# Attention: index parts summed in PSUM, another split of the sample count, and larger blocks counted on VectorE from phase four

**Profile.** How to read it: one execution, slowest core, us unless ns; L and a number is a source line. 1 busy time by engine, 2 the same in 40 slices (tenths; PEclk the granted TensorE clock), 3 DMA queues, 4 the chain that set the end, 5 groups by cost and what they waited for, 6 DMA issues and landing times.

```text
span 2668.7 us, 47410 instructions; the slowest of 8 cores (2650.0 to 2668.7 us)
## 1 busy us (share of the span) xinstructions
PE 2236.3 (84%) x14614; PEld 1137.5 (43%) x14844; DVE 1765.2 (66%) x3168; ACT 1221.2 (46%) x1872; POOL 552.7 (21%) x1045
## 2 busy tenths in 40 slices
PE   4985434666777789999999799898998989999999
PEld 3543312434444444444444344443444434444444
DVE  2778898878766543556666777676776764665557
ACT  1756787878877724311112544343443446111220
POOL 1542354322333300000000223222222230000000
PEclk9996655868889899999999999999999999999999
DMA  7312311333344382222233035648356363112203
GB/s 136 125 49 67 84 24 29 68 58 59 68 72 80 64 198 51 32 33 33 32 48 70 17 119 143 142 131 178 113 135 156 118 144 64 32 32 36 45 1 131
DMA packets 114898, 214.64 MB, mean 80 GB/s; under 512 B 8832, under 2 KB 47232, under 8 KB 114656
## 3 DMA queue, kind: packets, MB, share of 16 engines
q0 software_dynamic: 57536, 98.36, 22.4%
q1 hardware_dynamic: 57120, 113.23, 13.2%
HBM read 252.37 MB, written 49.17 MB: 113 GB/s over the span
## 4 chain that ended last, share of the span: by engine, by line
PE 64%; issue 10%; DVE 10%; ACT 7%; DMA 5%; POOL 3%; DVEq 0%; another core or an unknown queue 0%; ACTq 0%; POOLq 0%; SPq 0%
PE psall L1445 17%; PE psall L1471 16%; PE psall L1811 7%; PE psall L1781 3%; PE psall L1915 3%; DMA Wg<-w_ret_in 3%; PE psall L1336 2%; PE psall L388 2%; ACT junk L966 2%; PE psall L738 1%; PE psall L761 1%; ACT pT L927 1%; PE psall L739 1%; DMA Win<-w_att_in 1%; DVE junk L1138 1%
## 5 line engine op out<-in xcount | busy, mean ns | idle before, releaser
L1445 PE MATMUL psall<-HQ,W 128*128 128x512 bf16 (+1 forms) x2507 | 458.8, 342 | 3.7 <-issue 0.7
L1471 PE MATMUL psall<-W,U 128*128 128x512 bf16 (+1 forms) x2133 | 459.6, 379 | 2.3
L1565 DVE SCALAR_TENSOR_TENSOR x<-psall,nrs,x 128x512 f32<-128x512 f32 (+1 forms) x544 | 405.0, 750 | 54.6 <-PE psall L1471 3.8
L1509 ACT ACTIVATE R<-psall 128x512 bf16<-128x512 f32 (+1 forms) x320 | 161.1, 521 | 610.0 <-PE psall L1445 608.9
L1544 DVE TENSOR_TENSOR U<-R 128x512 bf16<-128x512 bf16 (+1 forms) x320 | 116.2, 378 | 334.8 <-ACT R L1509 334.8
L1445 PEld LDWEIGHTS psall<-HQ,W 128*128 128x128 bf16 x2560 | 216.7, 98 | 249.1 <-issue 9.6
L1471 PEld LDWEIGHTS psall<-W,U 128*128 128x128 bf16 (+1 forms) x2176 | 204.6, 98 | 245.4 <-issue 7.2
L1138 DVE TENSOR_SCALAR_CACHE_REDUCE junk<-acc,b_mid 128x640 bf16<-128x640 f32 (+6 forms) x168 | 237.3, 1412 | 19.3 <-DVE b_mid L1151 0.2
L966 ACT ACTIVATE junk<-acc,b_mid 128x768 bf16<-128x768 f32 (+6 forms) x168 | 228.6, 1361 | 28.8 <-POOL b_mid L1021 24.0
L761 PE MATMUL psall<-Vall,pT 128*128 128x129 bf16 x1088 | 98.9, 241 | 77.7 <-ACT pT L927 54.3
L927 ACT ACTIVATE pT<-psall 128x1024 bf16<-128x1024 f32 (+1 forms) x144 | 139.5, 972 | 46.2 <-PE psall L739 31.3
(11 more groups left out here) (292 smaller groups left out, 3604.0 us busy)
## 6 DMA issues: line engine op xcount, KB each, us to landing
stb<-st_in SPq DMA_DIRECT2D x64, 512.0 KB, 4.8
r_s<-stb SPq DMA_DIRECT2D x64, 512.0 KB, 3.6
W<-w_mlp_in POOLq DMA_DIRECT2D x16, 1024.0 KB, 14.9
W<-w_mlp_out POOLq DMA_DIRECT2D x16, 1024.0 KB, 10.7
xs<-x_p SPq DMA_DIRECT2D x16, 512.0 KB, 4.7
x<-x_p SPq DMA_DIRECT2D x16, 512.0 KB, 9.5
RT<-rot SPq DMA_DIRECT2D x16, 512.0 KB, 6.6
y_p<-x SPq DMA_DIRECT2D x16, 512.0 KB, 2.7
```

The costliest lines, as they stand in the source:

```text
L1445: last = pe.matmul(k.ps[u % 4][:, 0:n], lhsT=k.W1[w1_slot(l, fg)][:, kc, ffc * 128:(ffc + 1) * 128], rhs=k.HQ[:, kc, t0:t0 + n], start=(kc ...
L1471: return pe.matmul(k.ps[4 + (fg * 34 + c * 2 + half) % 4][out_part(c, half), :], lhsT=k.U[fg % 2][:, j, cols(c)], rhs=k.W2[fg % 3][:, j, h ...
L1509: act.activation(out=k.R[u % 2][:, 0:n], in_=k.ps[u % 4][:, 0:n], func=AF.Relu).then_inc(*E.u_r.up(l, fg, ffc, ti))
L1565: v.scalar_tensor_tensor(out=half_of(k, c, half), in0=k.ps[4 + u % 4][out_part(c, half), :], scalar=k.nrs[0:n, c:c + 1], in1=half_of(k, c, ...
```

**Starting point.**

| | before |
|---|---|
| time, median of 3 | 2670.12 us (lowest 2669.27) |
| the profiled execution | 2669.74 us, span 2668.7 us |
| busy PE, DVE, ACT, POOL | 2236.3, 1765.2, 1221.2, 552.7 us |
| first and last prompt count begin (core 0) | 219.3 and 931.9 us |
| first and last sample count begin | 331.9 and 432.1 us |
| L819 index matmul, PE | x256, 9.2 us busy, 184 ns each |
| L1035 GpSimd, waits for L1156 (DVE sample count) | 32.6 us |
| L971 (ACT sample count) waits for GpSimd's midpoint | 12.6 us |
| L1017 GpSimd, waits for L966 (ACT prompt count) | 357.0 us, 133 times |

**Computes.**

```python
def dsa_select_attend(q, qi, wi, k, v, ki, q_pos, k_pos, topk, rel_bias):
    causal = k_pos[None, :] <= q_pos[:, None]
    idx = jnp.einsum('thd,sd->ths', qi.astype(F32), ki.astype(F32))      # 4 index heads of 64
    score = jnp.einsum('th,ths->ts', wi.astype(F32), jax.nn.relu(idx))
    score = jnp.where(causal, score, -jnp.inf)
    _, sel = lax.top_k(score, topk)                                      # 256 keys for each query
    ...
    p = jax.nn.softmax(logits, axis=-1)
    o = jnp.einsum('tgrk,tkgd->tgrd', p, vs)
```

**Modification.** The samples' index product was written as 17 matmuls of 32 columns, 16 with the high and 16 with the low part of the query, in banks 6 and 7, and VectorE added the two. It is now 34 matmuls of 16 columns, each pair accumulated into the same 16 columns of bank 6, and VectorE's relu and weighting reads PSUM directly. The samples' count of 2112 columns was split 1056 on ScalarE and 1056 on VectorE; it is now 1312 and 800. In phases 4 to 7 the order in a pair is turned, so that ScalarE counts the block with 128 columns less and VectorE the larger; score and attention work of the pair follow in the turned order too.

```diff
-PAIRS = [(1, 0), (5, 4), (9, 8), (13, 12), (15, 14), (11, 10), (7, 6), (3, 2)]
+PAIRS = [(1, 0), (5, 4), (9, 8), (13, 12), (14, 15), (10, 11), (6, 7), (2, 3)]
...
-NKEY_A = NKEY_S // 2
+NKEY_A = 1312
...
         for c in range(17):
             lh = k.ITK[b % 2][:, c, :] if c < 16 else k.NTK[:]
-            last = pe.matmul(k.ps[6 + c // 16][:, c % 16 * 32:c % 16 * 32 + 32], lhsT=lh, rhs=k.QS[:, :, :, 4 * b:4 * b + 4], start=True, stop=True)
+            for part in range(2):
+                last = pe.matmul(k.ps[6][:, c * 16:c * 16 + 16], lhsT=lh, rhs=k.QS[:, part, :, 4 * b:4 * b + 4], start=(part == 0), stop=(part == 1))
         last.then_inc(*E.x_ps.up("i2", b))
...
-        pi = k.psall[:, 6 * 512:6 * 512 + 17 * 32].rearrange("p (c l x) -> p c l x", l=2, x=16)
+        pi = k.ps[6][:, 0:17 * 16].rearrange("p (c x) -> p c x", x=16)
         tmp = k.tmpI[:].rearrange("p c h t -> p c (h t)")
-        v.tensor_reduce(out=tmp, in_=pi.rearrange("p c l x -> p c x l"), axis=AX.X, op=ALU.add).then_inc(*E.x_dv.up("i2", b))
+        v.scalar_tensor_tensor(out=tmp, in0=pi, scalar=0.0, in1=k.WB[:, b, :].unsqueeze(1).to_broadcast([128, 17, 16]),
+                               op0=ALU.max, op1=ALU.mult).then_inc(*E.x_dv.up("i2", b))
         v.wait_ge(*E.x_dv("i2", b))
-        v.scalar_tensor_tensor(out=tmp, in0=tmp, scalar=0.0, in1=k.WB[:, b, :].unsqueeze(1).to_broadcast([128, 17, 16]),
-                               op0=ALU.max, op1=ALU.mult).then_inc(*ch.up())
-        v.wait_ge(*ch.now())
         v.tensor_reduce(out=k.ISa[:, :, b, :], in_=k.tmpI[:].rearrange("p c h t -> p c t h"), axis=AX.X, op=ALU.add).then_inc(*E.s_is.up(b))
```

**Estimate beforehand.** The prediction took the slower of ScalarE and VectorE, with short round trips, to bound attention's slots. Gains of 4.5, 4 and 3.5 us sum to 12 us, 2670 to 2658 us, range 2645 to 2671 us.

**Outcome.** Change in run time: -0.37%.

| | before | changed |
|---|---|---|
| time, median of all 13 executions | 2671.32 us | 2663.18 us |
| ratio of the undisturbed executions, with its 95% interval | | 0.9963 (0.9952 to 0.9974) |
| the same two kernels once more, on another occasion | 2669.33 us | 2661.18 us, ratio 0.9959 (0.9942 to 0.9975) |

The change saves 0.37%, which is (1 - 0.9963) x 2671 = 9.9 us. Executions in which the cores of one die ran at a lower clock and took longer are left out of the ratios, but not of the medians in the table. Lines of the changed kernel are one higher or one lower than those of before (L967 is the old L966, L1139 the old L1138, L1236 the old L1237).

What follows compares the result with a forecast made beforehand.

Steps and rivals of the forecast that it cites:

- First step: Sample index in attention: VectorE, bounding, loses a 722 ns reduction 16 times, 11.5 us; TensorE adds 9.2 us; 4.5 us gained.
- Second step: Sample count in attention: moving 256 columns takes 6.4 us off VectorE, adds 5.1 us to ScalarE; 4 us gained.
- Third step: Phases four to seven: ScalarE's counts 10.2 us less, VectorE's 12.8 us more; nothing won in phase four, 3.5 us after.
- The rival: Attention: VectorE's longer counts add 12.8 us, exposed doubled index matmuls 9.2 us, against 11.5 and 4 gained, giving 2677 us.

**Why the prediction was right, and where it was not.**

The forecast was 2658 us, 12 us less than 2670, in a range from 2645 to 2671 us. The kernel took 2663.18 us, 9.9 us less by the ratio. The total came near, in part by luck: one of its three terms, 4.5 us, did not exist, and the other two add up to 7.5 us, which lies low in the interval of the measured gain, 6.9 to 12.8 us.

**Main cause.** The gain is the sample count's new split and, less surely in its size, the prompt counts' new order. Both take work from the engine that the slot waits for and give it to one with idle time. Moving 256 of 2112 columns of the sample count from VectorE to ScalarE, alone, took the kernel from 2669.33 to 2662.75 us (0.9969, 0.9957 to 0.9981), of which the traces show 100.1 - 95.3 = 4.8 us between the first and the last sample count. Turning the pairs of query blocks from phase four on, so that ScalarE counts the shorter block of each, alone gave 2664.62 us (0.9984, 0.9972 to 0.9995).

**First step: TensorE adds the index parts, 4.5 us gained. Wrong; it gained nothing.** The step took VectorE, busy 87.49 of 101 us, for the one bound of the stretch. With this part alone the stretch from the first to the last index sum took 84.2 us against 83.8 us, although 722 ns had left VectorE's work for each of 16 sequences; with the whole change VectorE was busy 64.77 of 84 us in that stretch, against 75.52 us before. VectorE did lie on the chain of waits that ended last, with 6.9 to 36.5 us of some 84 on the eight cores; but a second path was just as long, as every core took 83.6 to 84.2 us whichever of the two its chain followed. With the index part alone VectorE's share of the chain is 3.3 us at most. The path that stayed is a ring through the DMA queue, ScalarE and GpSimd: an index gather of 4.4 us, ScalarE's cast, copy and count, GpSimd's midpoint, and the next gather behind it; in part it goes through TensorE, with 11.6 to 25.0 us of the chain. When GpSimd issued the gather ahead of the midpoint, on top of the whole change, the stretch fell from 84.5 to 81.3 us. The price of TensorE's doubled matmuls was real but small: with half of them left out the stretch took 82.8 us, 1.4 us less. The Trainium skill, page "Perfetto Trace Analysis", section "Identifying the Most-Contended Engine", says to optimise first the engine with the highest occupancy; this stretch disagrees, as 10.8 us of the most occupied engine's work were worth nothing, while in the stretch of the sample count, where VectorE is the most occupied too, relieving it paid.

**Second step: 6.4 us off VectorE's sample counts, of which 4 us are seen. Right.** The traces show 4.5 us with the whole change and 4.8 us with this part alone. VectorE's count fell from 1301 to 1034 ns, 1.04 ns a column, and ScalarE's grew from 1174 to 1388 ns, 0.84 ns a column. The Trainium skill, page "Vector Engine (DVE) Microarchitecture Reference", section "Measured stream behaviour on trn2", gives 1.0417 and 0.833 ns a column for the two engines; the trace agrees within 1%. ScalarE's 5.1 us more fell into the 12.3 us that it had waited for the midpoint, of which 3.5 us are left with this part alone. What it waited for lay with VectorE: GpSimd's wait for VectorE's half fell from 32.6 to 19.0 us.

**Third step: ScalarE's shorter counts from phase four on, 3.5 us. Right in direction, its size not settled.** Alone it gave 4.3 us by the ratio (1.3 to 7.5 us), and 3.5 us lies within that. With the whole change phase seven was 3.0 us shorter, more than the 0.107 x 24 = 2.6 us that left ScalarE's counts, and 2.5 us with the order turned alone: there the whole of ScalarE's saving is seen, where the prediction halved it. Phases four to six were 4.5 us shorter with the whole change and 1.9 us longer with the order turned alone, while cores of the two dies differed by 8.5 us in that stretch of the latter profile; on the faster die of each profile they took 309.9 us before, 309.3 us with the order alone and 305.0 us with the whole change. How much of the 4.5 us belongs to the order stays open.

**The rival** of the prediction, longer VectorE counts and exposed matmuls for 2677 us, did not come: VectorE's counts of up to 2346 ns fitted into its idle time, and the matmuls cost 1.4 us instead of 9.2. Those 9.2 us were the time that TensorE needed for all strings of 16 matmuls of 32 columns, taken once more for the doubled ones; measured, strings of twice as many at 16 columns kept it busy 15.7 us, 6.5 us more, and most of that was hidden.

**Behind attention** nothing was gained or given back: 1731.2 against 1732.9 us from the last mask to the end.

**What to carry to other kernels.**

Before you relieve the busiest engine, look for a second path of the same length. In the index stretch VectorE was busy 75.52 of 84 us and lay on the chain, yet 11.5 us less work bought nothing, as the path through the gather was as long; in the next stretch GpSimd waited 32.6 us for VectorE, ScalarE had idle time, and 6.4 us less work bought 4.8. Cores are a cheap test: where their chains go through different engines and the stretch lasts as long on each, two paths bound it, and both have to be shortened. In a slot that several engines share in a fixed order, follow one resource around until it comes back to itself, transfers included.

**What the runs showed of the hardware.**

- Halving the columns of a small matmul saves nearly nothing: a matmul of 32 columns took 184 ns and one of 16 columns 173 ns. All 256 of them, in 16 strings of 16, kept TensorE busy 9.2 us at 32 columns and 9.1 us at 16 columns (the run with the query's low part left out); one string took 0.58 us at 32 columns, and 0.94 us with twice as many at 16 columns. Splitting a matmul in two with the same total of columns therefore cost 0.36 us for each sequence.
- An index gather of 128 rows of 4 KB, 512 KB, took 4.4 us from issue to landing in the slots shown (4.2 to 4.8 us on the two cores read). The Trainium skill, page "DMA: Bandwidth & Descriptors", section "Anatomy of one DMA — SWDGE (gpsimd) path", gives 2.0 us plus bytes over 436 GB/s, by which this gather would take an estimated 3.2 us; the measurement is 1.2 us above it.
- In one and the same profile, cores took 81.5 us or 84 us for the same stretch of index sums, with nothing between 81.8 and 83.5. That was with half of the doubled index matmuls left out; what picks the one or the other was not looked for.
